# Row scales of x and h laid along the free dimension through DRAM, in place of products of ones with a diagonal

### What is the reference?

```python
def rmsnorm(x, g):
    y = x * rsqrt(mean(x * x, axis=-1, keepdims=True) + EPS)
    return y * g

xn = rmsnorm(x, norm_mix)
z = xn @ w_in                      # B, C, X, Q, K, V, gates A and B
...                                # short conv, attention, merge
h = x + merged @ w_o
hn = rmsnorm(h, norm_ffn)
u = causal_dwconv(hn @ w_up, ffn_conv_w) + ffn_conv_b
gate, val = u[..., :2816], u[..., 2816:]
out = h + (silu(gate) * val) @ w_down
```

### Which lines change?

The diagonals, their products and the copies go. ACT writes the 256 scales to DRAM in token order (single values of 4 bytes), waits for that write, and reads them back to all 128 partitions. For x the write is issued right after `rx` is there, ahead of the copies of the first section, and the read after the next weight split. For h the write is issued when `rh` is there, ahead of weight split 2, and the read between splits 2 and 3.

```diff
-        diag = sb("diag", [P, TT, P])
...
+        r_dram = nc.dram_tensor("r_rows", (2, TT, P), F32, kind="Internal").ap()
...
+            def store_r(which, r):
+
+                act.dma_start(r_dram[which].rearrange("t p -> p t"), r[:], allow_slow_non_contiguous=True).then_inc(r_stored[which], 16)
+
+            def load_r_row(which):
+
+                act.wait_ge(r_stored[which], 16)
+                row = r_dram[which:which + 1].rearrange("a t p -> a (t p)")
+                act.dma_start(r_row[:], row.to_broadcast([P, SEQ])).then_inc(r_row_landed[which], 16)
+
...
-                        if squares and i == 0:
+                        if squares and i == 0 and c == 0:
                             act.wait_ge(x_rms, 1)
+                            store_r(0, rx)
...
                     split_ahead(s, i + 1)
+                    if i == 0 and s == 1:
+                        load_r_row(0)
...
             h_squares(3)
+            act.wait_ge(h_rms, TT)
+            store_r(1, rh)
             split_hi(2, ffn_landed, 16, U_FFN)
+            load_r_row(1)
             split_hi(3, ffn_landed, 16, U_FFN)
...
-            broadcast_rms(rx, x_rms, 1)
...
-                take_r_row("x", 1)
+                dve.wait_ge(r_row_landed[0], 16)
...
-            broadcast_rms(rh, h_rms, TT)
             split_lo(2, U_FFN + 3)
-            take_r_row("h", 2)
             split_lo(3, U_FFN + 4)
...
+            dve.wait_ge(r_row_landed[1], 16)
             take_up(0, 0)
...
-                broadcast("x", 1)
...
-            pe.wait_ge(h_added, 1)
-            broadcast("h", 2)
...
-            pe.wait_ge(r_row_ready, 2)
             down(U_FFN + 5, 1, start=True)
```

More of the change, by code:

```diff
@@ L135, in build @@
         tb = banks[4:8]
-        r_ps = {"x": banks[5], "h": banks[0]}
+        r_dram = nc.dram_tensor("r_rows", (2, TT, P), F32, kind="Internal").ap()
         def feature_banks(n):
@@ L173, in build @@
         xn_ready, xn_hi, xn_split = sem("xn_ready"), sem("xn_hi"), sem("xn_split")
-        diag_ready, r_broadcast, r_row_ready = sem("diag_ready"), sem("r_broadcast"), sem("r_row_ready")
+        r_stored, r_row_landed = [sem(f"r_stored{i}") for i in range(2)], [sem(f"r_row_landed{i}") for i in range(2)]
         h_added, h_squared, h_rms_step, h_rms = sem("h_added"), sem("h_squared"), sem("h_rms_step"), sem("h_rms")
@@ L561, in quarter_lo_part @@
                     ins.then_inc(quarter_lo, 1)
[L563 to L573, removed]
             def xT_lo_part(k):
@@ L595, in _ @@
                               ALU.mult, ALU.add).then_inc(x_rms_step, 1)
-            dve.wait_ge(ident_ready, 1)
-            broadcast_rms(rx, x_rms, 1)
             def normalize_x():
-                take_r_row("x", 1)
+                dve.wait_ge(r_row_landed[0], 16)
                 dve.wait_ge(prm_landed, 16)
@@ L917, in token_product @@
                                   lambda h: weights(h, slot)[:, (k % 4) * 512:(k % 4 + 1) * 512], k == 0, k == KT - 1)
[L919 to L923, removed]
             def keep_busy(n):
```

### Where does the old version spend its time?

How to read it: one execution, slowest core, us unless ns; L and a number is a source line. 1 busy time by engine, 2 the same in 40 slices (tenths; PEclk the granted TensorE clock), 3 DMA queues, 4 the chain that set the end, 5 groups by cost and what they waited for, 6 DMA issues and landing times.

```text
span 456.9 us, 6405 instructions
## 1 busy us (share of the span) xinstructions
PE 452.3 (99%) x2306; PEld 385.3 (84%) x2306; DVE 345.9 (76%) x470; ACT 255.5 (56%) x313; POOL 11.6 (3%) x19
## 2 busy tenths in 40 slices
PE   8999999999999999999999999999999999999997
PEld 7888888888888888888888888888888888888885
DVE  4789674686764689868567569989988988988874
ACT  6887654746555554355334537667655656655631
POOL 1000130000000000000000030000000000000000
PEclk9999999999999999999999999999999999999999
DMA  8997755425255434456685245246555555556002
GB/s 260 336 333 255 300 184 184 179 98 184 93 184 185 181 134 160 170 185 230 235 323 184 88 184 212 76 185 220 229 184 186 181 189 197 178 194 216 37 1 92
DMA packets 14993, 84.76 MB, mean 186 GB/s; under 512 B 1664, under 2 KB 2048, under 8 KB 5632
## 3 DMA queue, kind: packets, MB, share of 16 engines
q1 hardware_dynamic: 14832, 84.39, 51.3%
q10 hardware_dynamic: 144, 0.14, 0.1%
HBM read 83.47 MB, written 1.05 MB: 185 GB/s over the span
## 4 chain that ended last, share of the span: by engine, by line
PE 93%; DVE 2%; DMA 2%; SPq 1%; ACT 1%; issue 0%
PE bank L908 27%; PE bank L889 15%; PE bank L890 15%; PE bank L891 15%; PE bank L910 14%; DMA raw<-stream 2%; PE bank L958 1%; PE bank L1067 1%; PE bank L999 1%; PE bank L990 1%; PE bank L1015 1%; SPq L230 1%; DVE qkv L882 1%; PE bank L1007 1%; DVE gates L588 0%; SPq L234 0%
## 5 line engine op out<-in xcount | busy, mean ns | idle before, releaser
L552 DVE TENSOR_TENSOR w_lo<-raw,w_hi 128x2048 fp32r<-128x2048 f32 x73 | 166.7, 2289 | 41.0 <-ACT w_hi L310 40.7
L310 ACT ACTIVATE w_hi<-raw 128x2048 fp32r<-128x2048 f32 x73 | 139.1, 1914 | 36.2 <-PE bank L891 32.4
L908 PE MATMUL bank<-acts,w_hi 128*128 128x512 f32 x544 | 136.8, 393 | 0.0
L889 PE MATMUL bank<-w_hi,acts 128*128 128x512 f32 x312 | 123.7, 397 | 0.0
L890 PE MATMUL bank<-w_lo,acts 128*128 128x512 f32 x312 | 121.7, 390 | 0.0
L891 PE MATMUL bank<-w_hi,acts 128*128 128x512 f32 x312 | 121.7, 390 | 0.0
L908 PEld LDWEIGHTS bank<-acts,w_hi 128*128 128x128 f32 x544 | 98.3, 189 | 18.1 <-DVE acts L791 0.2
L910 PEld LDWEIGHTS bank<-acts,w_lo 128*128 128x128 f32 x544 | 74.5, 190 | 5.5
L910 PE MATMUL bank<-acts,w_lo 128*128 128x256 f32 x544 | 76.1, 282 | 0.0
L891 PEld LDWEIGHTS bank<-w_hi,acts 128*128 128x128 f32 x312 | 58.6, 188 | 12.5
L889 PEld LDWEIGHTS bank<-w_hi,acts 128*128 128x128 f32 x312 | 58.7, 188 | 11.2
(11 more groups left out here) (101 smaller groups left out, 295.0 us busy)
## 6 DMA issues: line engine op xcount, KB each, us to landing
raw<-stream SPq DMA_DIRECT2D x73, 1024.0 KB, 4.8
raw<-stream SPq DMA_DIRECT2D x16, 256.0 KB, 7.4
x_tok<-x SPq DMA_DIRECT2D x4, 256.0 KB, 5.8
out<-qkv SPq DMA_DIRECT2D x4, 256.0 KB, 2.1
qkv<-xT SPq DMA_DIRECT2D x3, 256.0 KB, 6.8
qkv<-norm_ffn SPq DMA_DIRECT2D x1, 512.0 KB, 8.2
qkv<-xT ACTq DMA_DIRECT2D x1, 132.0 KB, 3.6
qkv<-xT SPq DMA_DIRECT2D x1, 128.0 KB, 5.6
```

The costliest lines, as they stand in the source:

```text
L310: act.activation(w_hi[:, slot, :], raw[:, slot, :], ACT.Copy).then_inc(hi_ready, 1)
L552: dve.tensor_tensor(w_lo[:, slot, :], raw[:, slot, :], w_hi[:, slot, :].bitcast(F32), ALU.subtract).then_inc(lo_ready, 1)
L889: pe.matmul(out_, st(0), mv(0), start=start, stop=False)
L908: pe.matmul(pair[:, a, :], weight_tile(0, k), operand(k, slice(0, 2 * SEQ)), start=k == 0, stop=False)
```

### How long did it take before?

| what | value |
|---|---|
| time, median of 3 | 459.22 us |
| profiled execution, its own time | 458.81 us |
| its span | 456.9 us |
| busy PE / PEld | 452.3 us (99%) / 385.3 us (84%) |
| busy DVE / ACT / POOL | 345.9 us (76%) / 255.5 us (56%) / 11.6 us (3%) |
| share of PE in the chain that ended last | 93% |
| weight split on ACT (L310), mean of one | 1914 ns |
| weight split on DVE (L552), mean of one | 2289 ns |
| granted PE clock | 1.000 |

### What was predicted before the run?

PE, busy 99% of the span, was taken to bound the kernel. +1.4 us at h and +0.15 at x, about +1.6 on 459.2, gave 460.8 us, between 459.1 and 463.4.

### What happened to the run time?

The edit cost 3.3% of the run time.

The kernel after takes 473.57 us (median of 6 runs, 472.18 to 474.96) against 458.80 us for the kernel before (6 runs): the ratio is 1.0326 with a 95% interval of 1.0312 to 1.0341. It is slower by 14.8 us, far outside the range of the prediction.

What follows compares the result with a forecast made beforehand.

Steps and rivals of the forecast that it cites:

- PE bounds the kernel: Whole kernel: PE is busy 99% of the span; four small products leave it at each place, 0.44 us of chain each.
- The write lands in about 2.9 us at h: At h: write issued to 274.45 us lands near 276.9, from 2.1 us for an undisturbed transfer and somewhat more for single values.
- The order on ACT carries the delay: At h: ACT's waits and issues move DVE's slot 3 split from 277.31 to about 279.2 us, `s_ready` from 292.81 to 294.7.
- The sum at h is +1.4 us: At h: PE, at the first `down` at 293.27 us before, waits until 294.7, which hides the saved 0.44; +1.4 us.
- At x only the issue ahead of the squares costs: At x: one 0.41 us issue delays ACT's squares from 28.72 to about 29.15 us, so PE starts about 0.15 us later.
- The contrary case: At h: write lands within the split, DVE gaps absorb most shift, PE keeps both 0.44 us; 458.4 us, no separate chance.
- the mechanism of the forecast: At h: the write's round trip delays ACT, then DVE's split, `take_up` and `s_ready`, so PE waits at the first `down`; +1.4 us.

### Why was the prediction wrong?

The main cause of the measured outcome is the landing of a DRAM write whose pieces of 4 B lie side by side: ACT's signal for 1 KB of scales came 8.7 us after the issue at h and 11.6 us after it at x. With the same round trip, but the write in 16 pieces of 64 B (ones in place of the scales), the kernel took 462.5 us in place of 473.6: 4.2 us over the kernel before, measured beside it, and not 14.8. That pieces side by side make the price is shown by the same 256 values written at a distance from each other: they landed in 1.6 us at h, and the kernels took 460.8 and 463.4 us (one run each).

- *PE bounds the kernel, and taking eight small products off it wins at most 0.44 us at each place.* Right, and it stayed that small.
- *The write lands in about 2.9 us at h (2.1 us, the landing of the 256 KB output stores, and somewhat more for single values).* This is the step that failed. It measured 8.75 us, though its packets were through 1.2 us after the issue and no other DMA ran for more than 4 us after them; the last 7.6 us passed before the signal. The prediction took the landing of large contiguous stores as the price of 256 adjacent values, a form that no row of the kernel before had. With the same 256 values of 4 B at 64 B or at 512 B from each other it landed in 1.6 us; as 16 pieces of 64 B in 1.3 us. The Trainium skill (DMA: Bandwidth & Descriptors, Specifications) says that below 512 B the DMA engine does read-modify-write. That fits a special price for small writes, but the spread values are as small and land after 1.6 us; what the runs show is that adjacency makes the price. What the memory does in those 7.6 us no trace shows.
- *The order on ACT carries the delay: split, wait for the write, issue the read, second split, `take_up`, `s_ready`.* The order was right, but the long landing changed which wait came last. The read landed another 5.5 us after it was issued, behind a weight transfer that was itself held up (9.2 us instead of 4.8), and `take_up` began at 293.73 us, set by the row; DVE's split had ended 0.8 us earlier, itself late by the write. PE therefore did not wait at the first `down`, as forecast, but ahead of it, for 7.5 us, for the bank that the first instruction of `take_up` empties. That addition does not read the row; DVE waits for the row ahead of it all the same. With the wait one instruction later the addition could have begun 0.8 us sooner, when the split ended; no run moved it. With the read moved to GpSimd, so that ACT never waits, the kernel was slower still, 477.9 us: the missing row is enough to hold PE up. There too PE stood ahead of that addition, 8.2 us; but `s_ready` needs the row as well and came 12.8 us after the multiplication by it began, so a later wait would mostly have moved PE's wait to the first `down` (an estimate from that trace).
- *The sum at h is +1.4 us.* It was +9.9: the 7.5 us of waiting, and 2.9 us more because the granted clock was at 0.50 when PE resumed (eight products in 3.75 us instead of 1.84), which the sum did not have, less 0.44. With the quick write of 16 pieces, PE's wait at the first `down` was 1.0 us, and that stretch was 0.8 us longer than before: this is the mechanism of the forecast, at about half its size.
- *At x only the issue ahead of the squares costs, +0.15 us; the row has some microseconds of slack.* The +0.15 does not come out of its own numbers: the squares would end at 29.15 us, 0.07 us before the 29.22 at which the products with the diagonal ended. It was +5.4. First, the diagonal had kept DVE waiting for the scale of x. Without it DVE began a weight split of 2.28 us at 24.99 us, just before GpSimd's `pow` at 25.22, and `pow` took 2.62 us instead of 0.71. The squares on ACT came later, PE stood for 2.1 us and its clock fell to 0.73 from 32 to 36 us (15 products there, 19 in the next 4 us). Keeping DVE back until the scale is there took `pow` to 0.72 us and this wait to 0.4, and with the quick write the time from 462.5 to 459.3 us. Second, the write took 11.6 us, ACT's split of slot 2 waited 7.5 us for it, and PE 1.5 us for DVE's splits behind that. The waits of 2.1 and 1.5 us leave 2.3 us, with the 0.44 won, for products at the lower clock.
- *The contrary case, both 0.44 us kept.* It did not happen in any run; the best one, 459.3 us, is 0.2% above the kernel before. (Twice 0.44 off 459.2 would also be 458.3 us and not the 458.4 given.)

Taken off one after the other, each kernel against the kernel before beside it: 14.77 us over it as changed, 4.15 with the write in 16 pieces, 0.84 with DVE kept back as well. So 10.6 us go with the adjacent tiny pieces (the signal, the held-up stream and read, the slow products after PE's wait), 3.3 with `pow` beside the split and what followed from it, and 0.8 are left for the round trip. These are steps in one order and add up by themselves; another order could share them out otherwise.

### What carries over to other kernels?

A round trip through DRAM in place of an on-chip turn has to be priced by its own form: take the landing of a write with pieces of that size and spacing from a trace, and add the read's (2.8 to 5.5 us here), before comparing with the 0.44 us of PE that it saves. None of the kernels with a quick write computes the layer: they carried ones, another order of the scales, or a row read from elsewhere, so what a correct quick form costs, with its reordering or its read of spread values, was not measured. An instruction that is taken out may also have been holding another engine back to good effect: look at what the freed engine now starts, and beside whom. And where PE is pushed to stand still, add the slow products after it, 2.9 us behind a wait of 7.5 us here.

### What did the runs show of the hardware?

- Writing 256 values of 4 B into 1 KB of DRAM at h landed 8.7 us after the issue, and 8.5 us in the kernel with GpSimd's read; at 64 B or 512 B spacing 1.6 us; 128 pieces of 8 B in the same 1 KB 3.0 us; 16 pieces of 64 B 1.3 us. At h the packets of the 256-piece forms, adjacent or spread, were through within 1.2 us of the issue.
- While the adjacent write was out, a weight transfer of 1 MB that was issued alone landed after 9.2 us in the changed kernel and 8.9 us in that with GpSimd's read, where the median is 4.8. At x the DMA engines moved 61 GB/s from 36 to 40 us at a busy share of 1.10; with the values 512 B apart 281 GB/s at 0.79.
- The same quick writes took 5.0 to 5.9 us (16 pieces) and 6.4 to 6.8 us (256 spread values) at x, where the weight stream kept the DMA engines about 90% busy.
- GpSimd's `pow` on 128x2 took 2.62 us in every kernel in which DVE's split of two SBUF tensors started ahead of it, and ended only after the split; 0.71 and 0.72 us where it ran alone. The add on 128x1 at h shows the same within the trace of the kernel before: 2.15 us beside a split, 0.20 us later without one. The Trainium skill (GPSIMD Engine Reference, 1. Specifications) says that GpSimd shares its SBUF interfaces with VectorE and contends with VectorE instructions that have two SBUF inputs; the traces agree, with 1.9 us of delay each time (2.62 against 0.71, 2.15 against 0.20).
- One issue of the write on ACT took 0.32 to 0.34 us for 16 pieces and 0.37 to 0.39 us for 256.
- PE's clock after a wait of about 2 us at x fell in some executions (0.73 in the changed kernel, 0.63 with 512 B spacing) and not in others (1.00 with 16 pieces and with 64 B spacing); after the 7.5 us at h it stood at 0.50.
